# Gated linear attention in a hybrid decoder step: the samples' decayed keys turned and split once a head, the norm moved behind the samples' split

## The edit

The decayed keys of the samples are multiplied into four copies of 32 columns each, for both groups of four samples, in `dec` (`decay_keys`). PE turns these once a head, in four transposes, into a PSUM bank beside the prompt's keys (`turn_kd`; the third call of it, of two transposes, goes away). ACT copies the bank to `kd_seq` in one piece (`save_keys`), and DVE replaces the first 64 rows by the low part (`key_parts`). For each sample ACT then masks the 128 rows into `kd_one` with one activation, and PE waits for that and for the split of the state. `seq_sel`, the mask, is loaded in eight pieces in place of one. On DVE the difference of the sums (`key_diff`) and the samples' split now stand in front of `normalise`; the differences of level 0, which are written to `dec`, wait until the keys are turned; and in the half of `decay_keys` the weights' low part moves by one half.

```diff
@@ -29,7 +29,8 @@
 AT_LOGITS = 0
-AT_KD = (7, 8, 9)
+AT_KD = (7, 8)
+AT_KEYS = 10
 AT_LEVEL = (8, 9, 10, 11, 12, 13, 14, 15)
@@ -218,7 +219,8 @@
         s_lo = put("s_lo", [P, KK, DV], F32R)
-        kd_rows = put("kd_rows", [P, NT + 1, DK], F32)
+        kd_rows = put("kd_rows", [P, NT, DK], F32)
+        kd_one = put("kd_one", [P, DK], F32R)
         ssq = put("ssq", [P, P], F32)
@@ -252,6 +254,7 @@
         b_gram, b_chunk = acc[0][:, 0:512], [acc[0][:, 0:512], acc[0][:, 512:1024]]
+        b_keys = b_chunk[1]
         b_out, b_smp = bank[:, 2, :], bank[:, 3, :]
@@ -288,7 +291,7 @@
         state_hi, seq_split = sem("state_hi"), sem("seq_split")
-        kd_hi, seq_kd, seq_mm, seq_upd = sem("kd_hi"), sem("seq_kd"), sem("seq_mm"), sem("seq_upd")
+        key_hi, kd_hi, seq_kd, seq_mm, seq_upd = sem("key_hi"), sem("kd_hi"), sem("seq_kd"), sem("seq_mm"), sem("seq_upd")
         st_in = [sem(f"st_in{n}") for n in range(2)]
@@ -581,10 +584,15 @@
             pool.dma_start(conv_rows[:, :], state_conv[0].rearrange("s r d -> (s r) d")).then_inc(const_in, 16)
-            pool.dma_start(seq_sel[:, :], const_f32[:, P + T:P + T + NS]).then_inc(const_in, 16)
+            for g in range(2):
+                w = TS // 2
+                for r in range(0, P, w):
+                    pool.dma_start(seq_sel[r:r + w, g * (NS // 2):(g + 1) * (NS // 2)],
+                                   const_f32[S0 + g * w:S0 + (g + 1) * w,
+                                             P + T + g * (NS // 2):P + T + (g + 1) * (NS // 2)]).then_inc(const_in, 16)
             mask_stage = mix_tile[:, :, :].rearrange("p a t -> p (a t)")[:, 0:NLEVEL * P]
             pool.dma_start(mask_stage, const_f32[:, P + T + NS:P + T + NS + NLEVEL * P]).then_inc(const_in, 16)
-            pool.wait_ge(const_in, 16 * 6)
+            pool.wait_ge(const_in, 16 * 13)
@@ -860,7 +868,7 @@
                     if m < 2:
-                        act.wait_ge(kd_turned, 3 * i + 2 + j)
+                        act.wait_ge(kd_turned, 2 * i + 2)
                     else:
@@ -889,15 +897,17 @@
             def save_kd(i, n):
-                act.wait_ge(kd_turned, 3 * i + n + 1)
-                if n < 2:
-                    if i:
-                        act.wait_ge(chunk_mm, (i - 1) * NCH + NT)
-                    A(kd_rows[:, 2 * n:2 * n + 2, :], b_out, ACT.Copy).then_inc(kd_saved, 1)
-                else:
-                    if i:
-                        act.wait_ge(seq_kd, i * NS)
-                    A(kd_rows[S0:P, NT, :], b_out[S0:P, 0:DK], ACT.Copy).then_inc(kd_saved, 1)
+                act.wait_ge(kd_turned, 2 * i + n + 1)
+                if i:
+                    act.wait_ge(chunk_mm, (i - 1) * NCH + NT)
+                A(kd_rows[:, 2 * n:2 * n + 2, :], b_out, ACT.Copy).then_inc(kd_saved, 1)
+
+            def save_keys(i):
+
+                act.wait_ge(kd_turned, 2 * i + 1)
+                if i:
+                    act.wait_ge(seq_mm, i * NS)
+                A(kd_seq[:, :, :], b_keys.rearrange("p (g d) -> p g d", g=2), ACT.Copy).then_inc(key_hi, 1)
             def save_v(i, m):
@@ -928,11 +938,9 @@
                 A(s_hi[:, :, :], states[:, j % 2, :, :], ACT.Copy).then_inc(state_hi, 1)
-                act.wait_ge(kd_saved, 3 * i + 3)
-                own, _, by_lo, _ = row_blocks(j // (NS // 2))
-                for rows in (own, by_lo):
-                    ins = A(kd_seq[rows, j % 2, :], kd_rows[own, NT, :], ACT.Copy, scale=seq_sel[own, j:j + 1])
-                ins.then_inc(kd_hi, 1)
+                act.wait_ge(seq_kd, i + 1)
+                A(kd_one[:, :], kd_seq[:, j // (NS // 2), :].bitcast(F32), ACT.Copy, scale=seq_sel[:, j:j + 1]
+                  ).then_inc(kd_hi, 1)
             def level_exp(i, l):
@@ -989,6 +997,9 @@
                     save_kd(i, n)
+                i = head_at(h, AT_KEYS)
+                if i is not None:
+                    save_keys(i)
                 i, m = bit_at(h - 1, AT_V)
...
@@ -1222,7 +1233,7 @@
                     pe.wait_ge(lvl_merged, NLEVEL * i)
-                    pe.wait_ge(kd_saved, 3 * i)
+                    pe.wait_ge(kd_saved, 2 * i)
                     if i > 1:
@@ -1239,13 +1250,17 @@
                         pe.wait_ge(chunk_sq, NT * i)
-                else:
-                    pe.wait_ge(kd_saved, 3 * i + n)
-                for c in ((0, 1), (2, 3), (NT,))[n]:
-                    t0 = c * P if c < NT else LAST
+                        pe.wait_ge(chunk_state, NT * i)
+                else:
+                    pe.wait_ge(kd_saved, 2 * i + n)
+                for c in range(2):
+                    t0 = (n * 2 + c) * P
                     for kk in range(KK):
-                        o = (c % 2 * KK + kk) * P
+                        o = (c * KK + kk) * P
                         tr = nc.tensor.transpose(b_out[:, o:o + P], mix_tile[:, kk, t0:t0 + P], ident[:, :])
+                        if n == 0:
+
+                            tr = nc.tensor.transpose(b_keys[:, o:o + P], dec[:, kk, c * P:(c + 1) * P], ident[:, :])
                 tr.then_inc(kd_turned, 1)
             def turn_v(i, m):
@@ -1292,7 +1307,7 @@
             def sample(i, j):
-                pe.wait_ge(seq_kd, i * NS + j + 1)
+                pe.wait_ge(kd_hi, i * NS + j + 1)
                 pe.wait_ge(seq_split, i * NS + j + 1)
@@ -1308,7 +1323,7 @@
                 for kk in range(KK):
-                    mm = nc.tensor.matmul(bank[:, kk, :], kd_seq[:, j % 2, kk * P:(kk + 1) * P],
+                    mm = nc.tensor.matmul(bank[:, kk, :], kd_one[:, kk * P:(kk + 1) * P],
                                           v2[:, j // (NS // 2), :], start=True, stop=True)
@@ -1317,7 +1332,8 @@
                     pe.wait_ge(v_saved, VV * (i + 1))
-                    pe.wait_ge(kd_saved, 3 * i + 3)
+                    pe.wait_ge(kd_saved, 2 * i + 2)
+                    pe.wait_ge(seq_kd, i + 1)
                     pe.wait_ge(qe_ready, i + 1)
@@ -1329,7 +1345,7 @@
                     if i + 1 < H:
-                        pe.wait_ge(kd_saved, 3 * i + 6)
+                        pe.wait_ge(kd_saved, 2 * i + 4)
                 if c < NT:
...
@@ -1610,6 +1626,8 @@
             def level_diff(i, l):
+                if l == 0:
+                    dve.wait_ge(kd_turned, 2 * i + 1)
                 B = LEVELS[l]
@@ -1688,14 +1706,13 @@
                                 ALU.subtract).then_inc(seq_split, 1)
-                own, under, _, under_lo = row_blocks(j // (NS // 2))
-                dve.wait_ge(kd_hi, i * NS + j + 1)
-                for rows in (under, under_lo):
-                    ins = V.scalar_tensor_tensor(out=kd_seq[rows, j % 2, :], in0=kd_rows[own, NT, :],
-                                                 scalar=seq_sel[own, j:j + 1],
-                                                 in1=kd_seq[own, j % 2, :].bitcast(F32),
-                                                 op0=ALU.mult, op1=ALU.subtract)
-                ins.then_inc(seq_kd, 1)
+
+            def key_parts(i):
+
+
+                dve.wait_ge(key_hi, i + 1)
+                V.tensor_tensor(kd_seq[0:S0, :, :], b_keys[0:S0, :].rearrange("p (g d) -> p g d", g=2),
+                                kd_seq[0:S0, :, :].bitcast(F32), ALU.subtract).then_inc(seq_kd, 1)
             def seq_values(i):
@@ -1769,19 +1786,29 @@
-            def decayed_keys(i):
+            def key_diff(i):
...
                 dve.wait_ge(v_turned, VV * i)
+                if i:
+                    dve.wait_ge(ssq_ready, (i - 1) * NCH + NT)
                 for view, w in ((prompt_blocks, P), (sample_blocks, LS)):
...
                 ins.then_inc(kd_diff, 1)
+
+            def decay_keys(i):
+
                 dve.wait_ge(kd_exp, i + 1)
                 dve.wait_ge(half_saved, NHALF * i + 4)
-                V.tensor_tensor(mix_tile[:, :, :], mix_tile[:, :, :], qk[:, 1, :, :], ALU.mult).then_inc(kd_ready, 1)
+                for kk in range(KK):
+                    both = [t.rearrange("p (g o t) -> p g o t", g=2, o=1).to_broadcast([P, 2, 4, TS // 2])
+                            for t in (mix_tile[:, kk, TP:T], qk[:, 1, kk, TP:T])]
+                    V.tensor_tensor(dec[:, kk, 0:2 * P].rearrange("p (g o t) -> p g o t", g=2, o=4), *both, ALU.mult)
+                V.tensor_tensor(mix_tile[:, :, 0:TP], mix_tile[:, :, 0:TP], qk[:, 1, :, 0:TP], ALU.mult
+                                ).then_inc(kd_ready, 1)
@@ -1796,9 +1823,12 @@
                     chunk_update(*ic)
-                ic = bit_at(h - 1, AT_MEAN)
-                if ic[0] is not None:
-                    normalise(h, *ic)
+                i = head_at(h, AT_KEYS)
+                if i is not None:
+                    key_parts(i)
+                i = head_at(h, AT_KD[0] - 1)
+                if i is not None:
+                    key_diff(i)
                 il = bit_at(h - 1, AT_LEVEL)
@@ -1808,6 +1838,9 @@
                     sample_split(*ij)
+                ic = bit_at(h - 1, AT_MEAN)
```

(14 more changed lines are left out.)

## The computation

```python
def gla_chunked(q, k, v, log_a, s0):
    ...
    def step(S, inp):
        qc, kc, vc, ac = inp
        b = jnp.cumsum(ac, axis=1)
        diff = b[:, :, None] - b[:, None, :]
        decay = jnp.exp(jnp.where(mask, diff, -jnp.inf))
        scores = jnp.sum(qc[:, :, None] * kc[:, None, :] * decay, axis=-1)
        o_intra = jnp.einsum('btsh,bshv->bthv', scores, vc)
        o_inter = jnp.einsum('bthk,bhkv->bthv', qc * jnp.exp(b), S)
        b_last = b[:, -1]
        k_dec = kc * jnp.exp(b_last[:, None] - b)
        S_new = jnp.exp(b_last)[..., None] * S + jnp.einsum('bshk,bshv->bhkv', k_dec, vc)
        return S_new, o_intra + o_inter
...
def mixer_layer(x, conv_buf, gla_state, norm_g, w_in, conv_w, w_alpha2, b_alpha,
                gla_norm_g, w_branch_a, w_branch_b, w_out):
    h = rmsnorm(x, norm_g)
    proj = jnp.einsum('bld,dp->blp', h, w_in)
    ...
    o, S_new = gla_chunked(qh, kh, vh, log_a, gla_state)
    o = rmsnorm(o, gla_norm_g).astype(x.dtype)
    zb = o.reshape(B, L, GLA_DV_TOT) * jax.nn.silu(gg)
    branch_b = jnp.einsum('blv,vd->bld', zb, w_branch_b)
    merged = jax.nn.sigmoid(ga) * branch_a + jax.nn.sigmoid(gb) * branch_b
    x = x + jnp.einsum('bld,de->ble', merged, w_out)
    return x, new_buf, S_new
```

## Where the time went without the edit

| | |
|---|---|
| median of 3 runs | 2601.68 us (2593.5 to 2603.39) |
| profiled execution, its own time | 2600.87 us |
| its span in the trace | 2599.1 us |
| PE busy (matmul) | 2506.7 us, 96% |
| PE weight loads (overlap) | 2462.8 us, 95% |
| DVE busy | 1818.7 us, 70% |
| ACT busy | 1086.3 us, 42% |
| POOL busy | 183.6 us, 7% |
| chain of waits, by engine | PE 85%, DVE 7%, DMA 3%, issue 2%, ACT 2% |
| mean granted clock of PE | 0.982 |

### Its profile

The page is one execution under the profiler, slowest core; times in us unless marked ns, Lnnn a source line. Parts: engine busy times, 40 slices in busy tenths (PEclk is TensorE's granted clock), DMA queues, the critical chain, the costliest instruction groups (busy, mean ns, idle before and its releaser), DMA issues.

```text
span 2599.1 us, 44420 instructions
## 1 busy us (share of the span) xinstructions
PE 2506.7 (96%) x18544; PEld 2462.8 (95%) x18544; DVE 1818.7 (70%) x2580; ACT 1086.3 (42%) x1588; POOL 183.6 (7%) x290
## 2 busy tenths in 40 slices
PE   8999998999999999999999999999998998999995
PEld 7998998989989999999999999999998998999995
DVE  6457667486587887878787788876668778875222
ACT  5343444344443434444443444444445345334332
POOL 1001001010010000000000011100000000011000
PEclk8999999999999999999999999999999999999997
DMA  6315335244262344433433346654447556556221
GB/s 192 82 50 162 92 90 168 63 126 128 87 188 84 98 114 114 114 98 107 108 96 105 106 133 173 173 139 125 125 135 228 152 166 225 152 170 216 81 81 73
DMA packets 438010, 332.56 MB, mean 128 GB/s; under 512 B 12388, under 2 KB 413200, under 8 KB 434864
## 3 DMA queue, kind: packets, MB, share of 16 engines
q1 hardware_dynamic: 410192, 226.97, 31.8%
q0 software_dynamic: 27632, 102.93, 11.9%
HBM read 268.80 MB, written 61.06 MB: 127 GB/s over the span
## 4 chain that ended last, share of the span: by engine, by line
PE 85%; DVE 7%; DMA 3%; issue 2%; ACT 2%; POOL 0%; ACTq 0%; SPq 0%; POOLq 0%; DVEq 0%
PE bank L1439 32%; PE acc L1439 24%; PE acc L1374 14%; PE acc L403 6%; PE acc L1279 2%; PE acc L1342 1%; PE bank L1307 1%; DMA raw<-in_w_out 1%; DVE states L1672 1%; DVE w_lo L379 1%; DMA out<-states 1%; PE bank L1339 1%; ACT w_hi L375 1%; DMA x_rows<-in_x_prompt 1%; PE bank L1336 1%
## 5 line engine op out<-in xcount | busy, mean ns | idle before, releaser
L1558 DVE TENSOR_TENSOR ring_lo<-pa,ring_hi 128x1024 fp32r<-128x1024 f32 x476 | 581.5, 1222 | 206.3 <-ACT ring_hi L838 198.6
L838 ACT ACTIVATE ring_hi<-pa 128x1024 fp32r<-128x1024 f32 x476 | 502.4, 1056 | 368.7 <-PE bank L1439 230.2
L1374 PE MATMUL acc<-act_y,w_hi 128*128 128x288 f32 x2560 | 522.7, 300 | 0.0
L1439 PE MATMUL bank<-act_x,ring_hi 128*128 128x288 f32 x2240 | 452.9, 296 | 11.9 <-DVE act_x L2138 8.6
L1439 PE MATMUL bank<-act_y,ring_hi 128*128 128x288 f32 x2112 | 426.6, 297 | 6.8 <-DVE act_y L2138 6.5
L1374 PEld LDWEIGHTS acc<-act_y,w_hi 128*128 128x128 f32 x2560 | 415.0, 191 | 2.9 <-issue 1.2
L1439 PE MATMUL acc<-act_x,ring_hi 128*128 128x288 f32 x1984 | 396.4, 294 | 0.0
L1374 PE MATMUL acc<-act_y,w_lo 128*128 128x288 f32 x1280 | 379.7, 297 | 0.0
L1439 PEld LDWEIGHTS bank<-act_x,ring_hi 128*128 128x128 f32 x2240 | 365.3, 191 | 13.2 <-DVE act_x L2138 9.6
L1439 PEld LDWEIGHTS bank<-act_y,ring_hi 128*128 128x128 f32 x2112 | 342.2, 190 | 7.5 <-DVE act_y L2138 7.0
L1439 PE MATMUL bank<-act_x,ring_lo 128*128 128x288 f32 x1120 | 334.1, 298 | 0.0
(11 more groups left out here) (307 smaller groups left out, 3184.7 us busy)
## 6 DMA issues: line engine op xcount, KB each, us to landing
pa<-in_w_in SPq DMA_DIRECT2D x208, 512.0 KB, 5.2
raw<-in_w_in SPq DMA_DIRECT2D x40, 1024.0 KB, 5.6
states<-in_state_gla POOLq DMA_DIRECT2D x32, 512.0 KB, 4.2
out<-states POOLq DMA_DIRECT2D x32, 512.0 KB, 3.7
pa<-in_w_branch_a SPq DMA_DIRECT2D x32, 512.0 KB, 5.1
pa<-in_w_branch_b SPq DMA_DIRECT2D x32, 512.0 KB, 4.6
raw<-in_w_out SPq DMA_DIRECT2D x16, 1024.0 KB, 6.0
gate_tile<-gate_d POOLq DMA_DIRECT2D x32, 288.0 KB, 3.4
```

Source lines behind the costliest of these rows:

```text
L838: A(ring_hi[g % RING][:, :], piece_of[src][u % 2][:, :], ACT.Copy).then_inc(part_hi, 1)
L1374: mm = nc.tensor.matmul(half_bank[h % 2][:, 0:HALF], (w_hi, w_lo)[a][par][:, k * P:(k + 1) * P], y_of(k, b, j), start=(k == 0 and n == 0), ...
L1439: mm = nc.tensor.matmul(out, (ring_hi, ring_lo)[a][r][:, k * P:(k + 1) * P], slot_of(slot, b)[:, k, :], start=(p in (0, 1, 3) and k == 0 a ...
L1558: V.tensor_tensor(ring_lo[g % RING][:, :], piece_of[SOURCE[p]][u % 2][:, :], ring_hi[g % RING][:, :].bitcast(F32), ALU.subtract).then_inc( ...
```

## A guess before measuring

PE was taken to bound the kernel, waiting for DVE in the first stage. From 2601.7 us, 22 us of waits won came off and 2 us of costs were added: 2582 us, range 2573 to 2596 us.

## Timing with the edit

Faster: a run takes 1.2% less time than it did.

The changed kernel takes 2571.93 us (median of 4 runs, 2565.38 to 2573.05), the kernel before 2599.93 us beside it (4 runs, 2593.5 to 2603.39). The ratio is 0.9882, with a 95% interval of 0.9869 to 0.9895: 28 us less by the medians, about 30 by the ratio and by the two profiled executions. The profiled execution took 2571.0 us, its span is 2569.2 us, PE's mean granted clock 0.985.

What follows compares the result with a forecast made beforehand.

Steps and rivals of the forecast that it cites:

- The size of the waits won: First stage, before samples' matmuls: of PE's 27.9 us in 18 waits for DVE's low keys, 22 us would be won.
- The costs: Two more transposes a head on PE, extra multiplies of 0.43 us and one split a head on DVE: together 2 us.
- The part played by the keys: Two multiply-subtracts a sample leave DVE's path behind the state's split: 0.95 us over 18 waits gives 17 us.
- The norm: Normalising moves behind the samples' split on DVE: at least 1.96 us leave the path in halves that have a mean.
- The strongest way to the other side: Level 0's difference waits for turned keys, the delayed norm holds PE in later halves: about 2620 us; chance of slower 0.06.

## Looking back

### Why the prediction was wrong, and where it was right

The prediction was 2582 us with a range of 2573 to 2596 us; measured were 2571.9 us, 1 us below the range: faster as forecast, but by 28 to 30 us (ratio 0.9882, interval 0.9869 to 0.9895) and not by 20.

The main cause of the outcome: DVE came late to what the samples need, because of the order of its work, and PE stood still for it and then ran slower. With DVE's new order alone, and the samples' keys still split for each sample, the kernel took 2572.7 us against 2600.9 us before, which is the whole gain within the intervals. PE's waits in the first stage fell from 30.3 to 8.8 us by the change, and the time that PE spent at half of its clock from 30.7 to 10.2 us; of the latter, 17.1 us before and 3.4 us after began at one of these waits.

- **The size of the waits won: right, though not by the terms it was built from (see the keys and the norm below).** The prediction took 22 of 27.9 us of PE's wait in front of the samples as won. Won were 25.0 us, since one wait of 2.9 us is left; new ones of 3.5 us came, 2.9 us in four for the sum of squares behind the delayed norm and 0.6 us for the later weights. All of PE's waits in the stage together fell by 21.5 us.
- **The clock: the step that failed.** The sum charged only the time in which PE stood still, and nothing for what a long wait does to the matmuls behind it. After the wait of 3.0 us in front of a head's sixth sample the granted clock was 0.50 for the next 3 us, and a matmul of 512 columns took 0.79 us instead of 0.50 us. The stage has 20.5 us less at half clock, which is worth half of that, 10.2 us: in the traces of the two kernels and of six variants of them the first stage less PE's waits and less half of its time at half clock (and less the fillers, where there were any) came to 718.2 to 720.6 us. Of the 10.2 us, 6.8 us belong to stretches that began at a wait of PE (13.7 us less of them), and 3.4 us to a slow stretch of another kind, of which the changed kernel's trace has one and the other trace two, and whose cause is open. Over all executions the granted clocks say the same more roughly: the mean was 0.983 in 20 executions of the kernel before and 0.9855 in four of the changed one, by my estimate some 14 us less at half clock, worth 7 us. This, with the 2 us of costs that did not show, is the piece that is missing between 20 and 28 to 30 us. The Trainium skill, "TensorE: Matmul & The Clock Gate", section "What's actually happening", says that this clock is gated by how busy the engine has been of late, and knows two states, 1.2 and 2.4 GHz; the trace agrees in the two levels, 1.00 and 0.50, and in the slow stretches behind long waits; the slow stretches of the other kind came with PE busy without a gap.
- **The costs: too high.** 2 us were charged for transposes, multiplies and one split a head. The stage's rest changed from 719.1 to 718.5 us: no cost can be seen in PE's work. What the change did cost is the 3.5 us of new waits, which the sum did not hold.
- **The part played by the keys: near in size, but it does not add to the rest.** The two multiply-subtracts of 0.48 us that DVE makes for each sample were priced at 0.95 us on 18 waits, 17 us. The keys once a head alone, with DVE's old order, took 13.9 us off PE's waits, and 21.6 us off the time with what the clock gave back. With the new order in place they gave nothing that can be told from zero (2572.7 against 2571.9 us). Both remedies free DVE ahead of the same waits, so their gains do not add.
- **The norm: overrated as to what it covers.** The prediction meant to cover most of a wait of 3.0 us with the norm's move, but no norm stands in that half; the last one is made in the half before it. With the keys made once a head and the old order in the half of the keys, moving the norm brought nothing (2582.7 us with it moved, 2579.3 us without); put back in front in the changed kernel, it made seven waits of 1.2 to 1.6 us at the fourth and fifth samples, 9.4 us, and took away 3.5 us of others; PE's waits in the stage were 5.8 us longer, and the time 7.4 us.
- **The weights' low part: not priced at all.** Moving this one subtraction of 2.28 us by one half, in the kernel before and with nothing else, took the time from 2599.7 to 2581.2 us. This order made the waits of 3.0 us: in that half DVE updated a sample's state 5.2 us after PE's matmuls for it, behind the update came the split for the sixth sample, on which PE stood, and also the store (5.3 us) and the load (3.8 us) of the states' two buffers, on which the seventh sample hung. The prediction knew the move and read DVE's rows as sums, and did not ask what stood in front of the update.
- **The strongest way to the other side did not come.** It was that the level's differences wait for the turned keys. DVE did wait for them, 12.9 us in four, but PE never waited for the level: its rows have no wait for `dec`.

A wait is not worth its length in every place. Filler matmuls (their output is read by nobody) in PE's longest waits of the kernel before took 10.2 us out of the time at half clock and left the kernel where it was, 2600.3 us, ratio 0.9998 (0.9988 to 1.0008): the wait of the seventh sample grew from 0.42 to 2.43 us, and it started within half a microsecond of the same moment, since its state was still on its way. So in that place the half-speed stretch cost nothing of its own, since it lay in front of a wait for the state. The 10.2 us of the clock are a share in the account of the stage; no run here won them without taking away the cause of the waits.

What stays open is another kind of slow stretch, such as 285.7 to 292.5 us in the kernel before: PE had not waited there but had run small matmuls (64 columns, and a few transposes of 128) since 282.3 us when its granted clock fell to 0.5. The traces have between none and three of these in the first stage, and no run tells why. Each is worth some 3 us between one execution and another, so the 7 us of the norm, the split of the 10 us of the clock and the small differences are known no finer than that. It is not explained either why the 2.1 us wait of the fourth sample was followed by a slow stretch in one head of the kernel before and not in the other three, and why a wait of 2.8 us in the changed kernel with the norm put back in front had none behind it.

### What to carry to other kernels

A wait of the engine that sets the time should be priced with the clock behind it: look at the granted clock of the few microseconds after each long wait, and add half of the time at the low level, unless what comes next waits for something else anyway. Follow the wait back through the order of the helper engine before a term is given to the instruction named in the row: the last instruction in front of a wait need not be what made it late, and moving a 2.3 us instruction whose result is not yet needed may do what a rewrite of the named one does. Where a ring of two buffers is stored and loaded again, ask first when its update is done.

### What the runs showed of the hardware

The granted clock of PE fell to 0.5 within a microsecond of the end of a 3.0 us wait and stayed there from 251.6 to 255.0 us in the kernel before. With matmuls whose output nobody used in the place of the wait it was 1.00 from 252 to 255 us. It was also 0.57 in the mean from 285 to 293 us, with PE busy all the time: small matmuls and transposes first, the projection's 288-column matmuls from 288.5 us on.

```profile
285.00:293.00 8.00, 8.00 (x43) 7.95 (x42) 3.57 (x11) 1.85 (x3) 0.00 (x0) 0.57 0.61 182
```
